# Held weight loads, TensorE transposes in the first layer and early out tiles in a four-layer streaming encoder

## The diff under test

Order of loads, transposes and out tiles.

Weight loads, gains and `pool_mix` now wait for the latest transposing DMA that stands before them in the program (`turned`). The o units are released once the last tile of out has been through `pre_tile`. In the last mixer chunk an out tile is put behind each of four channel groups (first block) or behind the last two (second block); these use one PSUM bank pair, taken from the mixer's small matmuls. The channel groups run 3 to 0. In the first layer the nine tiles of the first block are transposed by matmuls against an identity and copied out of PSUM by ScalarE, and the first loads are chained by reads of earlier ones. In out, the reciprocal root of `pre_tile` is taken on GpSimd by a power; one multiply of the mixer goes from VectorE to ScalarE; squares are written over the matmul's used input. The last two out tiles add on VectorE, and the second block leads with four u pairs. The scheduler's costs are changed too.

```diff
+EARLY = (0, 2)
+ZORDER = (3, 2, 1, 0)
...
-    for j in range(4):
+    for j in ZORDER:
...
+        def load_gain(slot, row, kind="d"):
             g = gv[slot]
-            dma(SP, g.ap(0, D), gain_d[row:row + 1, :].broadcast_to([128, D]), writes=[g.r(0, D)], cost=2.0)
+            dma(SP, g.ap(0, D), gain_d[row:row + 1, :].broadcast_to([128, D]), writes=[g.r(0, D)], cost=1.8,
+                kind=kind, after=turned)
 
 
         wseq = [(l, ui) for blk in range(2) for l in range(L) for ui in range(NU)]
         wstate = {"issued": 0, "used": 0, "live": set()}
+        turned = []
+
+        wgate = {}
...
-                dma(POOL, sv.ap(0, UNIT), wts_d[l, ui], writes=[sv.r(0, UNIT)], kind="w")
+                dma(POOL, sv.ap(0, UNIT), wts_d[l, ui], reads=wgate.pop(q, ()), writes=[sv.r(0, UNIT)], kind="w" if q >= NSLOT else "f", cost=3.1, after=turned)
...
-        def rstd_tok(src, p, jk):
+        def rstd_tok(src, p, used, eng=ACT):
 
             a1, r1, v1 = ss_col(p)
-            act((jk.rows(p), 0, D), src, AF.Square, accum=(a1, r1))
+            (sv, slo, shi) = src
+            if isinstance(used, V):
+                oj, rj, sj = used.rows(p).ap(0, D), [used.r(0, D)], sv.ap(slo, shi)
+            else:
+                (vs, lo) = used
+                w0, st = vs[0].off, vs[1].off - vs[0].off
+                oj = vs[0].b.t[0:p, w0:w0 + 8 * st].bitcast(BF16).rearrange("p (k c) -> p k c", k=8)[:, :, lo:lo + 128]
+                rj = [v.r(lo, lo + 128) for v in vs[:8]]
+                sj = sv.ap(slo, shi).rearrange("p (k c) -> p k c", k=8)
+            act_op(oj, rj, sj, [sv.r(slo, shi)], AF.Square, D, sv.b.psum, scale=1.0 / 32, accum=(a1, r1))
             a2, r2, v2 = ss_col(p)
+            if eng == POOL:
+                tt(POOL, (v2, 0, 1), (v1, 0, 1), (epsv.rows(p), 0, 1), ALU.add)
+                tt(POOL, (v2, 0, 1), (v2, 0, 1), (halfv.rows(p), 0, 1), ALU.pow)
+                return (a2, r2)
             ev = epsv.rows(p)
-            act((v2, 0, 1), (v1, 0, 1), AF.Ln, scale=1.0 / D, bias=(ev.ap(0, 1), ev.r(0, 1)), kind="root")
+            act((v2, 0, 1), (v1, 0, 1), AF.Ln, bias=(ev.ap(0, 1), ev.r(0, 1)), kind="root")
             act((v2, 0, 1), (v2, 0, 1), AF.Exp, scale=-0.5, kind="root")
             return (a2, r2)
 
         hst_ctr = [0]
 
-        def pre_tile(t, gslot):
+        def pre_tile(t, gslot, used, eng=ACT, pair=None):
 
             p = t["p"]
             x = xv[t["x"]].rows(p)
-            rs = rstd_tok((x, 0, D), p, junk[t["k"]])
-            hb = hst[hst_ctr[0] % 2].rows(p)
+            k = hst_ctr[0] % 2
             hst_ctr[0] += 1
+            hb = hst[k].rows(p)
+            rs = rstd_tok((x, 0, D), p, used, eng)
             stt((hb, 0, D), (x, 0, D), rs, (gv[gslot].rows(p), 0, D), ALU.mult, ALU.mult)
             a = H0 + t["a"]
-            src, dst = hb.ap(0, D), h3[:, :, a:a + p]
-            P.op(SP, lambda h: h.dma_start_transpose(out=dst, in_=src), reads=[hb.r(0, D)],
-                 writes=[hv[kt].r(a, a + p) for kt in range(KT)], dma=True, kind="t")
-
-        def final_tile(t, gslot, dst):
+            dst, wr = h3[:, :, a:a + p], [hv[kt].r(a, a + p) for kt in range(KT)]
+            if pair is not None:
+                mixing[0] = True
+                P.begin()
+                for kt in range(KT):
+                    mm((pair[kt // 4], kt % 4 * 128, kt % 4 * 128 + p), (hb, kt * 128, kt * 128 + 128), (ident.rows(p), 0, p),
+                       True, True)
+                P.end()
+                mixing[0] = False
+                o = pair[0].off
+                src = pst[:, o:o + 2 * PBANK].rearrange("p (k c) -> p k c", k=KT)[:, :, 0:p]
+                act_op(dst, wr, src, [(b_ps, o, o + 2 * PBANK)], AF.Copy, KT * p, True)
+                return
+            src = hb.ap(0, D)
+            turned.append(P.op(SP, lambda h: h.dma_start_transpose(out=dst, in_=src), reads=[hb.r(0, D)],
+                               writes=wr, dma=True, kind="t"))
+            del turned[:-1]
...
+        load_x(first[0])
+        load_gain("pre", G_PREM, "f")
+        load_x(first[1])
+        load_x(first[2])
+        wgate.update({0: (xr(first[1]["x"]),), 4: (xr(first[4]["x"]),), 6: (xr(first[7]["x"]),)})
         issue_weights(2)
-        for t in btiles[0][1:3]:
+        dma(POOL, pmbuf.ap(0, 512), pm_d[0], writes=[pmbuf.r(0, 512)], cost=0.8, kind="f")
+        issue_weights(2)
+        dma(SP, vec.ap(0, NV), vec_d, writes=[vec.r(0, NV)], cost=1.0, kind="f")
+        load_x(first[3], (sr(2),))
+        for t in first[4:6]:
             load_x(t)
-        dma(POOL, pmbuf.ap(0, 512), pm_d[0], writes=[pmbuf.r(0, 512)], cost=0.8)
-        dma(SP, vec.ap(0, NV), vec_d, writes=[vec.r(0, NV)], cost=1.0)
+        issue_weights(2)
+        load_x(first[6], (sr(4),))
+        for t in first[7:]:
+            load_x(t)
+        for bb, dd in ((b_stp, stp_d), (b_stc, stc_d), (b_uo, stf_d)):
+            dma(SP, bb.t[:, :], dd, writes=[(bb, 0, bb.width)], cost=1.0, kind="f")
         v3 = b_vec.t[:, :].rearrange("p (l c) -> p l c", l=L)
         sg, sp_ = v3[:, :, V_GPOOL:V_GPOOL + 4], v3[:, :, V_PSCALE:V_PSCALE + 4]
-        for t in btiles[0][:3]:
-            pre_tile(t, "pre")
+        for i, t in enumerate(first[:3]):
+            pre_tile(t, "pre", junk[i % 2], ACT, [banks[2 * i], banks[2 * i + 1]])
         P.op(DVE, lambda h: h.tensor_tensor(sg, sg, sp_, ALU.mult), reads=[vec.r(0, NV)], writes=[vec.r(0, NV)])
-        late_pre = []
-
-        def first_loads():
-            issue_weights()
-            for t in btiles[0][3:]:
-                load_x(t)
-            for bb, dd in ((b_stp, stp_d), (b_stc, stc_d), (b_uo, stf_d)):
-                dma(SP, bb.t[:, :], dd, writes=[(bb, 0, bb.width)], cost=1.0)
-
-        late_pre += [(t, "pre") for t in btiles[0][3:]]
+        late_pre = [(t, "pre", True) for t in first[3:]]
...
-                zu = [[next_unit("z"), next_unit("z")] for j in range(4)]
+                zu = {j: [next_unit("z"), next_unit("z")] for j in ZORDER}
+                ou = [next_unit("o") for _ in range(4)]
                 if ring[0] % 2:
                     ring[0] += 1
                 zr = [(ring[0] + i) % 8 for i in range(8)]
                 zc = [0, 0, 0]
-
-                def zbank(kind, zr=zr, zc=zc):
-                    base, n = ((0, 4), (4, 2), (6, 2))[kind]
+                zlay = [((0, 4), (4, 2), (6, 2))]
+
+                def zbank(kind, zr=zr, zc=zc, zlay=zlay):
+                    base, n = zlay[0][kind]
...
-                    ts((cav, 0, n), (cu, 2, 2 + n), vcol(l, V_CW + 8 + j), ALU.mult)
+                    act((cav, 0, n), (cu, 2, 2 + n), AF.Copy, scale=vcol(l, V_CW + 8 + j))
...
-                ou = [next_unit("o") for _ in range(4)]
-                for ti, t in enumerate(tiles):
-                    pk, = tile_mm([t], cat, KT, ou, ti == len(tiles) - 1)
-                    post_tile(t, pk, POOL)
-                    pre_tile(t, "pre")
+                todo = list(tiles)
+
+                def out_tile(pk=None):
+                    t = todo.pop(0)
+                    pk, = tile_mm([t], cat, KT, ou, pk=pk)
+                    post_tile(t, pk, (cat, t["a"]), DVE if len(todo) < 2 else POOL)
+                    pre_tile(t, "pre", (cat, t["a"]), POOL)
+
+                i = 0
+                for ci in range(len(chunks)):
+                    lastc = ci == len(chunks) - 1
+                    if lastc:
+                        zlay[0] = ((0, 4), (4, 1), (5, 1))
+                    for nj, j in enumerate(ZORDER):
+                        z_part(j, ci, i)
+                        i += 1
+                        for _ in range(2):
+                            if late_pre:
+                                t, gs, te = late_pre.pop(0)
+                                pre_tile(t, gs, junk[len(late_pre) % 2 if te else 0], ACT, [zbank(0), zbank(0)] if te else None)
+                        if lastc:
+                            for (_, q) in zu[j]:
+                                release(q)
+                            if nj >= EARLY[bi]:
+                                out_tile(zr[6] // 2)
+                    if ci == 0:
+                        assert not late_pre
+                        load_gain("post", 4 * l + G_POSTM, "d" if bi or l else "f")
+                        load_gain("pre", 4 * l + G_PREF)
+                ring[0] = zr[0]
+                while todo:
+                    out_tile()
+                for (_, q) in ou:
+                    release(q)
...
+                nlead = NLEAD + bi
+                lead = [next_unit("u") for _ in range(nlead)]
```

More of the change, by code:

```diff
@@ L90 @@
     LOOK = {PE: 24, ACT: 48, DVE: 48, POOL: 40, SP: 24}
+    PE_SLACK = 1.0
     LAT = {PE: 0.25, ACT: 0.12, DVE: 0.10, POOL: 0.12, SP: 0.0}
@@ L168, in schedule @@
             for e in stale:
-                best, b_start = None, 0.0
+                best, b_start, held = None, 0.0, False
                 for it in queue[e][:self.LOOK[e]]:
```

(93 more changed lines are left out.)

22 lines of the change are left out of this document (12 added, 10 removed).

## What the kernel has to compute

```
for l in range(DEPTH):                        # 4 layers, D_MODEL 1024, D_FF 2816
    h = rmsnorm(x, g_pre_mix)
    z = h @ w_in                              # [v_pool | B | C | u], 4 x 512 columns
    pooled = multiscale_pool(v)               # trailing windows 2, 4, 8, 16, minus the token
    ya = einsum(pooled, pool_mix) * pool_scale
    yb = gb * causal_dwconv(gc * u)           # three taps
    mix = concat(head_rmsnorm(ya), head_rmsnorm(yb)) @ w_out
    x = x + rmsnorm(mix, g_post_mix)
    h = rmsnorm(x, g_pre_ffn)
    up = causal_dwconv(h @ w_up)              # three taps
    f = (silu(up[:D_FF]) * up[D_FF:]) @ w_down
    x = x + rmsnorm(f, g_post_ffn)
y = rmsnorm(x, g_final)
```

## The kernel as it stood

| what | value |
|---|---|
| median of three runs | 3047.61 us (lowest 3042.02) |
| profiled execution: its own time / its span on the slowest core | 3042.94 / 3041.1 us |
| TensorE busy | 2718.3 us (89%) |
| VectorE, ScalarE, GpSimd busy | 1858.4, 1443.1, 1078.4 us |
| chain that ended last | TensorE 69%, DMA 11%, VectorE 7%, ScalarE 5%, issue 4%, GpSimd 3% |
| weight unit, issue to landing (360 of them) | 6.2 us |
| transposing DMA, issue to landing (136) | 3.1 us |
| ScalarE, sum of squares of a 128x1024 tile, from PSUM / from x | 1013 / 1055 ns |
| VectorE, scaling of a 128x1024 tile, from PSUM / from x | 1283 / 1306 ns |

### One profiled run, no edit

One profiled execution on the slowest core, in us unless ns is written; L12 is line 12 of the kernel. 1 busy time (PEld: TensorE's weight loads), 2 busy tenths in 40 slices (PEclk: granted clock), 3 DMA queues, 4 the chain that ended last, 5 costly groups with the idle time before them and its releaser, 6 DMA issues.

```text
span 3041.1 us, 44400 instructions; the slowest of 8 cores (2992.6 to 3041.1 us)
## 1 busy us (share of the span) xinstructions
PE 2718.3 (89%) x13771; PEld 1364.3 (45%) x13920; DVE 1858.4 (61%) x2154; ACT 1443.1 (47%) x2661; POOL 1078.4 (35%) x1140
## 2 busy tenths in 40 slices
PE   1969998799988999988998879996999979995998
PEld 0535545355444554544553334442444434442443
DVE  1857737677366774656755657465764757564773
ACT  2654436644356443464444544355543644355443
POOL 1534404434044441343421524144431534143430
PEclk9989999999999999998999989998999989998999
DMA  9654438544286441854338554285545654286531
GB/s 178 103 84 73 70 47 107 98 78 69 43 100 106 81 69 33 104 97 92 67 80 185 86 87 78 45 129 96 87 68 98 93 93 82 43 132 91 90 55 52
DMA packets 203702, 263.88 MB, mean 87 GB/s; under 512 B 147024, under 2 KB 148432, under 8 KB 203472
## 3 DMA queue, kind: packets, MB, share of 16 engines
q0 software_dynamic: 52992, 189.82, 37.4%
q1 hardware_dynamic: 150480, 71.21, 14.7%
HBM read 406.88 MB, written 9.29 MB: 137 GB/s over the span
## 4 chain that ended last, share of the span: by engine, by line
PE 69%; DMA 11%; DVE 7%; ACT 5%; issue 4%; POOL 3%; SPq 0%; DVEq 0%; ACTq 0%; another core or an unknown queue 0%; POOLq 0%
PE psum_all L499 69%; DMA sb_h<-sb_hs 9%; DVE sb_r L547 3%; POOL sb_x L536 3%; ACT sb_tp L523 2%; ACT sb_r L523 2%; DVE sb_tp L547 1%; ACT sb_ss L523 1%; DMA sb_x<-xp 1%; DVE sb_hs L547 1%; DVE sb_r L536 1%; DVE sb_r L559 1%; DMA yp<-sb_x 0%; DVE sb_x L536 0%; DVEq L285 0%
## 5 line engine op out<-in xcount | busy, mean ns | idle before, releaser
L499 PE MATMUL psum_all<-sb_h,sb_w 128*128 128x386 bf16 (+5 forms) x9536 | 1806.1, 350 | 277.0 <-DMA sb_h<-sb_hs 165.0
L499 PEld LDWEIGHTS psum_all<-sb_h,sb_w 128*128 128x128 bf16 x9600 | 947.3, 99 | 1113.1 <-issue 351.4
L547 DVE SCALAR_TENSOR_TENSOR sb_r<-psum_all,sb_vec,sb_r 128x976 f32<-128x976 f32 (+8 forms) x1000 | 1015.2, 1031 | 355.4 <-ACT sb_r L523 220.7
L536 POOL TENSOR_TENSOR sb_r<-sb_r 128x1152 bf16<-128x1152 f32 (+22 forms) x412 | 634.5, 1542 | 782.0 <-ACT sb_r L523 323.9
L499 PE MATMUL psum_all<-sb_w,sb_r 128*128 128x512 bf16 (+1 forms) x3996 | 891.0, 379 | 19.6 <-ACT sb_ss L523 8.6
L523 ACT ACTIVATE sb_r<-psum_all,sb_vec 128x976 f32<-128x976 f32 (+8 forms) x540 | 477.1, 889 | 788.2 <-PE psum_all L499 519.5
L499 PEld LDWEIGHTS psum_all<-sb_w,sb_r 128*128 128x128 bf16 (+1 forms) x4080 | 394.2, 98 | 509.4 <-issue 57.1
L547 DVE SCALAR_TENSOR_TENSOR sb_tp<-psum_all,sb_ss,sb_g 128x1024 f32<-128x1024 f32 (+1 forms) x136 | 174.4, 1283 | 339.1 <-ACT sb_ss L523 338.9
L523 ACT ACTIVATE sb_r<-sb_r 128x384 f32<-128x384 f32 (+9 forms) x452 | 328.4, 734 | 109.9 <-DVE sb_r L536 68.2
L547 DVE SCALAR_TENSOR_TENSOR sb_hs<-sb_x,sb_ss,sb_g 128x1024 bf16<-128x1024 f32 (+1 forms) x128 | 167.0, 1306 | 302.9 <-ACT sb_ss L523 171.5
L579 POOL DMA_DIRECT2D sb_w<-wts x360 | 204.8, 570 | 327.0 <-PE psum_all L499 285.9
(11 more groups left out here) (35 smaller groups left out, 472.3 us busy)
## 6 DMA issues: line engine op xcount, KB each, us to landing
sb_w<-wts POOLq DMA_DIRECT2D x360, 512.0 KB, 6.2
sb_g<-gains SPq DMA_DIRECT2D x33, 512.0 KB, 5.7
sb_x<-xp SPq DMA_DIRECT2D x16, 512.0 KB, 15.6
yp<-sb_x SPq DMA_DIRECT2D x16, 512.0 KB, 2.7
sb_h<-sb_hs SPq DMA_TRANSPOSE x136, 3.1
sb_pm<-pm POOLq DMA_DIRECT2D x8, 128.0 KB, 5.7
sb_tp<-gains SPq DMA_DIRECT2D x1, 512.0 KB, 3.9
sb_uo<-stf SPq DMA_DIRECT2D x1, 352.0 KB, 28.3
```

Of the source, the lines that this page charges most:

```text
L499: P.op(PE, lambda h: h.matmul(oa, la, ra, start=start, stop=stop), reads=[lv.r(llo, lhi), rv.r(rlo, rhi)], writes=[ov.r(olo, ohi)], cost=m ...
L536: P.op(eng, lambda h: h.tensor_tensor(oa, aa, ba, op), reads=[av.r(alo, ahi), bv.r(blo, bhi)], writes=[ov.r(olo, ohi)], cost=t_dve(ohi - o ...
L547: P.op(DVE, lambda h: h.scalar_tensor_tensor(oa, aa, sc, ba, op0, op1), reads=reads, writes=list(ors), cost=t_dve(n))
```

## Measured

The edit saved 5.3% of the run time.

The changed kernel takes 2877.38 us (median of four runs, lowest 2874.61) against 3044.82 us beside it: ratio 0.947, 95% interval 0.9409 to 0.9532. That is 168 us less. The profiled execution has a span of 2873.0 us on its slowest core.

A forecast was written before the change was run, and what follows sets the result against it. TensorE was taken to bound the kernel, busy 2718.3 of 3041.1 us. Start 35, transposes 75, mixer 25 and clock 40 sum to 175 us off 3047.6: 2875 us predicted, range 2790 to 2975.

The forecast's parts named there:

- The transposes' term: Out phase: holding weight loads cuts TensorE's waits for transfer-transposes from 102 us to about 25, gaining 75 us.
- The start's term: Kernel start: transposing on TensorE and loading in need order start matmuls near 20 us, not 63.30; 35 us gained.
- The mixer's term: Mixer: waits on VectorE's results partly filled by early out tiles and one VectorE operation moved to ScalarE; 25 us gained.
- The clock's term: Out phases: the lowered granted clock loses some 90 us over eight passes; shorter gaps give 40 us back.
- The way to slower: 24 early out tiles delay mixer parts, held loads block GpSimd: 113 us lost, 35 gained, about 3125 us; chance 0.04.

## Looking back

### Why the prediction was right, and which of its terms were not

**The main cause.** The time fell from 3044.82 to 2877.38 us in the main because weight loads are now issued behind the transfers that put h in place, instead of beside them. With a plain DMA in place of the transposing one, the holding added alone to the kernel before took its ratio from 0.9886 to 0.9598 of the kernel before, 88 us; taken away alone from the changed kernel it took it from 0.9414 to 0.9721, 93 us. In both cases the intervals do not overlap. These are times of the slowest core; by the median core it is 77 us and 63 to 86 us, because without the holding the cores also lie further apart. Transfers with a weight load beside them went from 50 to 31 of 136 when the holding was added and from 44 to 68 of 127 when it was taken away. Since the holding alone gains that in the old order with the old costs, the scheduler's new costs are not the main cause either. A new order on the other engines is hardly it either: with the holding alone, by operation, tile and shape, 99.6% of TensorE's matmuls, 98% of VectorE's and 99% of ScalarE's instructions stand where they stood, against 71% of GpSimd's, which issues the loads. Taken away from the changed kernel, the holding does shift VectorE's list (83% in place), so that experiment is the less clean of the two. The gain of 88 to 93 us is near two thirds of the 144 us that the whole change is worth with the plain DMA, and over half of the measured 168 us.

**The mechanism.** Before, a transposing DMA took 3.07 us alone and, by core, 10.1 to 16.7 us with weight loads in flight (medians). It was forecast that these DMAs queue behind the loads that freed weight slots set off, and the waits show it: TensorE's wait for them fell from 165.0 to 13.2 us, of which 63.3 us was the start, where TensorE now does the transposing itself. What the forecast did not see is the second path: with the holding taken away TensorE waited only 7.4 us for these DMAs, while VectorE waited 85.7 us to reuse the two staging buffers that they read, and mixer products queued behind it.

**The transposes' term, 75 us forecast.** It was sized by TensorE's own row, 102 us outside the start. The holding measured 88 to 93 us, clock and VectorE's path included. Right in size, a little low, and partly by luck: of the 88 us with the holding alone, 41.5 us is TensorE's wait for these DMAs, 40 us its wait for the mixer products that VectorE was late with, and 17 us came back with the clock, while other waits grew.

**The start's term, 35 us forecast.** This step was mis-sized. The first w_in matmul did move from 63.30 to 20.44 us. But with the old order of loads and DMAs for the first block's tiles put back (plain DMAs everywhere) the kernel lost 15 to 16 us on the cores of one die and 25 us on those of the other, and that although its first matmul then came at 78.93 us. After the new start TensorE does not run freely: in the kernel's first 80 us it is busy 44.7 us, DMA is at 0.83 and then 1.00 of its time, and the clock is granted at 0.89, part of it at the lower of its two levels (1.2 GHz).

**The mixer's term, 25 us forecast, in part for early out tiles.** The step on the early tiles was wrong: they were to fill waits on VectorE's mixer results, and the largest of these hardly moved, 59.7 to 55.8 us. With the plain DMA, the first four cores take 2850.9 to 2858.3 us without early tiles and 2850.2 to 2857.6 us with them. That is two effects that cancel. In layer one of the first block w_down begins 17 us later with them (350.5 against 333.5 us); the seven later passes (a pass is one layer of one block) gain it back, 3.4 us of it in layer two. Early tiles move work that TensorE has to do in any case, and once loads are held little idle time is left in the mixer for them to fill: under 2 us in six of the seven later passes.

**The clock's term, 40 us forecast.** This was the worst-sized. The mean clock did rise from 0.965 to 0.980, but before the change more than half of the half-clock time had no matmul in it. On the cores profiled TensorE was busy in 93.3 us of half-clock time before and in 78.4 us after. At half speed a busy microsecond does half a microsecond's work, so 7.5 us came back; by the medians of the eight cores, 93 and 68 us, it is 12 us. The forecast took the granted clock over whole windows, idle stretches included, and these were already counted as idle time in the other terms.

**The sum.** 175 us were forecast and 168 us measured, with errors that cancel, so that the sum came so close is partly luck. The start was put 10 to 20 us too high, and the clock's 40 us had nothing left of its own, since what came back is within the holding's figure; against that the holding was put 13 to 18 us too low and the mixer 15 to 25 us. Between the kernel before with the holding and the changed kernel without early tiles, both with the plain DMA, cores 0 to 3 went from about 2922 to 2855 us. Some 15 to 25 us of these 67 us is the start; 40 to 50 us is left. By the traces most of it lies in the mixer: over the seven passes behind the first, TensorE's idle time up to the last `pool_mix` matmul went from 44 to 15 us, and from there to w_down from 78 to 63 us (core 1 of both). In layer two the mixer's stretch took 80.80 us with TensorE busy 72.67 us in the first of these kernels (first line: the window, its length, then TensorE's busy time), and 70.10 us with TensorE busy 69.03 us in the second:

```profile
441.80:522.60 80.80, 72.67 (x434) 41.79 (x434) 66.49 (x100) 50.43 (x107) 44.16 (x72) 1.00 0.69 119
...
419.10:489.20 70.10, 69.03 (x418) 40.42 (x417) 57.19 (x81) 52.66 (x113) 42.29 (x69) 1.00 0.70 123
```

Which edit does it (a multiply moved to ScalarE, the earlier place of the pooled subtraction, the power on GpSimd, squares written over used input, the new costs) was not taken apart and stays open. So does where the 24 us lie by which the whole change is worth more with the transposing DMA (168 us) than with the plain one (144 us).

**The way to slower** that was named, held loads blocking GpSimd and early tiles delaying the mixer, 113 us, did not come about. Its first half could hardly come: the kernel's `after` enters the scheduler's model alone, and no instruction waits on the chip for a transpose to land before a weight load, though the change was described as such a wait. The holding is a place in GpSimd's list. Its second half does not show either: the 17 us that early tiles lose in layer one are lost behind the mixer.

There the place in the list is not late enough. In layer one of the changed kernel two weight loads and `pool_mix` go out from 174.81 us on, after the second-last transpose, issued at 174.24 us, and ahead of the last, issued at 176.37 us. The last lands only at 187.24 us (issue and landing by the trace's records), VectorE waits 8.13 us to copy from it, and TensorE 8.06 us for VectorE. With the plain DMA it is the same, 8.99 and 8.92 us; without early tiles all transfers of this layer go out ahead of these loads, and neither wait is there. TensorE's clock is granted at 0.95 from the end of that mixer to w_down with early tiles and at 0.99 without, which adds to the loss. The timeline of the changed kernel (start us, us, engine, line, operation, idle before):

```profile
174.24 4.17 SPq L717 DMA_TRANSPOSE sb_h<-sb_hs  x2
...
174.81 1.13 POOL L587 DMA_DIRECT2D sb_w<-wts  x2
...
175.91 0.55 POOL L587 DMA_DIRECT2D sb_pm<-pm  x1
...
187.34 0.17 DVE L970 COPY sb_hc<-sb_h 128x16 bf16<-128x16 bf16 x1 [8.13 <-DMA sb_h<-sb_hs]
...
189.00 7.28 PE L507 MATMUL psum_all<-sb_h,sb_w 128*128 128x386 bf16 x35 [8.06 <-DVE sb_r L555]
```

### What to carry to other kernels

When a small transfer on the critical path shares its time with bulk loads that nobody needs soon, issue the loads behind it: here that was worth 88 to 93 us, and TensorE did not wait for the loads later (1.4 us in all for weights in the changed kernel, 3.5 us before). Look at where they go out in the trace: a place in a list that a model has chosen can still be ahead of the last transfer. Look for a slow transfer's cost in the wait of whoever must reuse its source as well as in the wait of its reader. Count a lowered clock only where the engine was busy: idle time at half clock is idle time already. And when an edit seems worth nothing, compare stage by stage: the early tiles lost 17 us in one pass and gained it back in seven.

### What the runs showed of the hardware that was not expected

A plain DMA of 128x1024 bf16 in runs of 256 bytes takes 2.89 us alone, nearly the 3.07 us of the transposing DMA of the same tile. Beside weight loads both are several times slower: the medians of the eight cores are 10.4 to 12.7 us and 10.1 to 16.7 us in the kernel before, and over all 136 transfers of a core the plain ones sum to 837 to 867 us, the transposing ones to 955 to 1083 us.

Turning a 128x1024 tile on TensorE, as eight matmuls against an identity, took 1.01 us at the first groups of the start and 0.61 us later on (at 56.98 us of the timeline).
